# A ones-product per group in place of eight after the per-layer input embedding, and the inverse deviations of v computed on GpSimd

**Trace summary.** The page is one execution under the profiler, slowest core; times in us unless marked ns, Lnnn a source line. Parts: engine busy times, 40 slices in busy tenths (PEclk is TensorE's granted clock), DMA queues, the critical chain, the costliest instruction groups (busy, mean ns, idle before and its releaser), DMA issues.

```text
span 2582.2 us, 44292 instructions; the slowest of 8 cores (2572.8 to 2582.2 us)
## 1 busy us (share of the span) xinstructions
PE 2476.2 (96%) x14676; PEld 1374.2 (53%) x14676; DVE 1113.9 (43%) x2350; ACT 1045.2 (40%) x1949; POOL 674.9 (26%) x869
## 2 busy tenths in 40 slices
PE   6999999979999999999999999999798999999985
PEld 3666444445456664455566554445453666544543
DVE  3421721376763216235522654116675621442456
ACT  5312611348672126144522543124576412431344
POOL 0000400265650004013400431006465200310232
PEclk9999999989999999999999999999899999999998
DMA  9643444533555434445444644444345444444632
GB/s 201 111 80 67 81 78 68 87 75 65 94 90 89 75 67 81 78 84 93 83 75 86 107 76 81 74 74 85 67 92 80 86 74 74 74 82 74 137 61 83
DMA packets 72701, 218.75 MB, mean 85 GB/s; under 512 B 12672, under 2 KB 17184, under 8 KB 72448
## 3 DMA queue, kind: packets, MB, share of 16 engines
q0 software_dynamic: 52272, 187.78, 43.2%
q1 hardware_dynamic: 20208, 28.14, 4.0%
HBM read 386.34 MB, written 9.63 MB: 153 GB/s over the span
## 4 chain that ended last, share of the span: by engine, by line
PE 87%; DVE 4%; ACT 3%; issue 3%; DMA 1%; SPq 1%; POOL 1%; DVEq 0%; ACTq 0%; POOLq 0%
PE PS L1211 47%; PE PS L1221 23%; PE PS L1343 4%; PE PS L1354 4%; PE PS L1262 2%; PE PS L1302 1%; ACT L1377 1%; PE PS L1294 1%; PE PS L1364 1%; SPq L1937 1%; DMA XS<-xG 0%; DVE TB L1636 0%; DVE HS L1661 0%; PE PS L1245 0%; PE PS L1276 0%
## 5 line engine op out<-in xcount | busy, mean ns | idle before, releaser
L1211 PE MATMUL PS<-HS,RING 128*128 128x512 bf16 (+2 forms) x7040 | 1239.6, 338 | 6.3 <-DMA RING<-W 3.4
L1211 PEld LDWEIGHTS PS<-HS,RING 128*128 128x128 bf16 x7040 | 688.6, 98 | 549.5 <-issue 13.6
L1221 PE MATMUL PS<-HID,RING 128*128 128x512 bf16 (+2 forms) x3520 | 617.8, 338 | 0.0
L1852 POOL DMA_DIRECT2D RING<-W x352 | 191.8, 546 | 1484.3 <-PE PS L1211 895.3
L1608 DVE TENSOR_TENSOR HID<-TM,PS 128x512 bf16<-128x512 f32 (+2 forms) x440 | 256.0, 583 | 694.9 <-PE PS L1211 678.5
L1397 ACT ACTIVATE TM<-PS 128x512 f32<-128x512 f32 (+2 forms) x440 | 225.2, 514 | 752.6 <-PE PS L1211 749.0
L1221 PEld LDWEIGHTS PS<-HID,RING 128*128 128x128 bf16 x3520 | 344.4, 98 | 269.7
L1860 POOL TENSOR_TENSOR XS<-XS,TB 128x512 f32<-128x512 f32 (+2 forms) x300 | 309.1, 1046 | 237.5 <-DVE TB L1636 234.3
L1619 DVE TENSOR_TENSOR PS<-SQY,PS 128x512 f32<-128x512 bf16 (+2 forms) x180 | 106.2, 590 | 386.2 <-ACT SQY L1408 385.5
L1408 ACT ACTIVATE SQY<-PS 128x512 bf16<-128x512 f32 (+2 forms) x210 | 108.0, 515 | 396.5 <-PE PS L1221 370.4
L1661 DVE SCALAR_TENSOR_TENSOR HS<-XS,VECT,PS 128x512 bf16<-128x512 f32 (+2 forms) x320 | 187.5, 637 | 39.3 <-ACT PS L1430 38.9
(11 more groups left out here) (119 smaller groups left out, 1446.1 us busy)
## 6 DMA issues: line engine op xcount, KB each, us to landing
RING<-W POOLq DMA_DIRECT2D x352, 512.0 KB, 5.2
HID<-HID SPq DMA_DIRECT2D x128, 65.8 KB, 2.8
XS<-xG SPq DMA_DIRECT2D x12, 512.0 KB, 9.9
...
```

The costliest lines, as they stand in the source:

```text
L1211: ins = mm(pbank(st, 0, n), wtile(l, (name, j), s, (0 if kind == "Ug" else 1024) + k * 128), Hk(s, g, k), start=k == 0, stop=k == KC - 1)
L1221: ins = mm(pbank(st, 0, n), wtile(l, (name, u // 16), s, (u % 16) * 128), HJ(s, g, j), start=j == 0, stop=j == JC - 1)
L1852: eng.dma_start(out=dst[:, 0:SLOT], in_=Wd[l * NW + WPOS[key]]).then_inc(sem, 16)
```

**Old kernel.**

| what | value |
|---|---|
| time of three executions | 2588.06, 2590.26, 2841.36 us; median 2590.26 us |
| the profiled execution's own time | 2583.85 us |
| its span, slowest core (core 4) | 2582.2 us; the eight cores 2572.8 to 2582.2 us |
| mean granted TensorE clock, all cores | 0.986 to 0.988 |
| busy on core 4 | PE 2476.2 us (96%), DVE 1113.9 (43%), ACT 1045.2 (40%), POOL 674.9 (26%) |
| matmuls of line 1245 (`SY`) | 88 |
| GpSimd instructions | 869 |

**Task.**

```python
def rms_norm(x, g):
    return x * rsqrt(mean(x * x, axis=-1) + EPS) * g

def trunk_layer(x, p, ...):
    x = x + 0.5 * rms_norm(swiglu(rms_norm(x, f1_pre), ...), f1_post)      # U1, D1
    z = rms_norm(x, m_pre) @ w_in                                          # mixer, "I"
    ...
    v = layer_norm(gelu(b_v).reshape(n, t, 4, 128), b_lng, b_lnb)          # per head of 128
    y_b = gelu(b_u) * (chunk_spatial_mix(v, b_ws, b_bias))                 # chunks of 128 tokens
    ...
    x = x + rms_norm(concat(y_a, y_b, y_c) @ w_out, m_post)                # O
    x = x + 0.5 * rms_norm(swiglu(rms_norm(x, f2_pre), ...), f2_post)      # U2, D2
    gate = sigmoid(rms_norm(x, e_pre) @ e_wg)
    x = x + rms_norm(gate * (p @ e_wp), e_post)                            # embedding, "P"
```

**Change tried.** Two things are done. First, for the embedding stage of both halves of layer 0 and of half 0 of layer 1 (`gathered(ph)`, eight groups in all), the squares of y are summed as in the D and O stages: ACT writes the square of m=0 into the PSUM bank, DVE adds the other seven (`fo`), and PE does one ones-product on the last sum. That is 56 matmuls of line 1245 fewer and 56 DVE additions more. The last stage (layer 1, half 1) keeps its eight products a group. Second, `vrs` moves from DVE to GpSimd for all 18 pairs: nine DVE instructions go, ten GpSimd instructions come, with a wait after each of the first nine on a semaphore of GpSimd's own, and a wait for the sample chunk's `vn` where the buffers of the pair two before are reused. The planner's and the list's tables get durations for it (2.0 and 1.8 us).

```diff
+def gathered(ph):
+
+    return ph[1] == "P" and (ph[0] < L - 1 or ph[2] == 0)
...
+            if gathered(ph):
+                if m:
+                    P.put("dve", te + 1.6, ("fo", ph, g, m))
+                if m == KC - 1:
+                    P.put("pe", te + 3.2, ("SY", ph, g, m))
+                    P.ready[ph, g] = te + 3.6
...
-            P.put("dve", te + 1.6, ("vrs", ph, pi))
+            P.put("pool", te + 1.6, ("vrs", ph, pi))
...
+                if gathered(ph):
+                    pe.wait_ge(("fo", ph, g, m))
+                else:
+                    if m == 0:
+                        pe.wait_ge(*P.before[st])
+                    pe.wait_ge(("sy2", ph, g, m))
+                mm(sbank(ph, g), ONESB[:], SQY[buf["sy2", ph, g, m]][:, 0:n], start=m == 0 or gathered(ph), stop=m == KC - 1).then_inc(inc, 1)
...
-                dve.wait_ge(*[("vst", ph, c) for c in pair])
-                own(ts(out=VE, in0=MV[:, 0:w4, 1], scalar1=EPS, scalar2=None, op0=ALU.add))
-                own(ts(out=IT, in0=VE.bitcast(I32), scalar1=1, scalar2=None, op0=ALU.logical_shift_right))
-                own(ts(out=IT, in0=IT, scalar1=-1.0, scalar2=1597463007.0, op0=ALU.mult, op1=ALU.add))
-                cur = IT.bitcast(F32)
-                for it in range(2):
-                    own(stt(out=T4, in0=cur, scalar=-0.5, in1=cur, op0=ALU.mult, op1=ALU.mult))
-                    own(tt(out=T4, in0=T4, in1=VE, op=ALU.mult))
-                    ins = stt(out=RS, in0=T4, scalar=1.5, in1=cur, op0=ALU.add, op1=ALU.mult)
...
+                pool.wait_ge(*[("vst", ph, c) for c in pair])
+                no = pair_no(ph, pi)
+                if no >= 2 and any(chunk_list(pair_at(no - 2)[0][2])[c][3] for c in pair_at(no - 2)[1]):
+                    pool.wait_ge(("vn", pair_at(no - 2)[0]))
+                own(eng.tensor_scalar(out=VE, in0=MV[:, 0:w4, 1], scalar1=EPS, scalar2=None, op0=ALU.add))
+                own(eng.tensor_scalar(out=IT, in0=VE.bitcast(I32), scalar1=-0.5, scalar2=1597463007.0, op0=ALU.mult, op1=ALU.add))
+                cur = IT.bitcast(F32)
+                for it in range(2):
+                    own(eng.tensor_tensor(out=T4, in0=cur, in1=cur, op=ALU.mult))
+                    own(eng.tensor_tensor(out=T4, in0=T4, in1=VE, op=ALU.mult))
+                    own(eng.tensor_scalar(out=T4, in0=T4, scalar1=-0.5, scalar2=1.5, op0=ALU.mult, op1=ALU.add))
+                    ins = eng.tensor_tensor(out=RS, in0=T4, in1=cur, op=ALU.mult)
```

More of the change, by code:

```diff
@@ L460, in embed @@
             P.put("pool" if sy_pool(ph, m) else "act", te + 1.0, ("sy2", ph, g, m))
-            late.append(("SY", ph, g, m))
-            if len(late) > 2:
-                P.pe(late[-3], mm_us(GROUPS[s][late[-3][2]][1]))
-                if late[-3][3] == KC - 1:
-                    P.ready[ph, late[-3][2]] = P.clock + 0.2
-            if m == 0:
+            if gathered(ph):
[5 more added lines that the diff above has]
+                else:
+                    pass
+            else:
+                late.append(("SY", ph, g, m))
+                if len(late) > 2:
+                    P.pe(late[-3], mm_us(GROUPS[s][late[-3][2]][1]))
+                    if late[-3][3] == KC - 1:
+                        P.ready[ph, late[-3][2]] = P.clock + 0.2
+            if m == 0 and gathered(ph):
+                P.take(("sy2", ph, g, 0), SBANK[s][g], *[("t" if final else "h", ph, g, k) for k in range(KC)])
+            elif m == 0:
                 P.take(("SY", ph, g, 0), SBANK[s][g], *[("t" if final else "h", ph, g, k) for k in range(KC)])
         for i in (2, 1):
-            P.put("pe", P.clock + 3.6 - 0.4 * i, late[-i])
+            if late:
+                P.put("pe", P.clock + 3.6 - 0.4 * i, late[-i])
         for st in late[-2:]:
@@ L688 @@
 ACT_KINDS = ["silu", "sq", "yc", "LY", "xq", "LX", "tc", "avc", "bcp", "cvi", "cbq", "lnsq", "lnr", "lns", "gv", "gu", "th", "sy2", "pad", "padA"]
-DVE_KINDS = ["gmul", "fo", "t", "xf", "h", "glu", "fax", "lnm", "lnv", "vst", "vrs", "vap", "vn", "sps", "ya", "y2", "chs", "wsm",
+DVE_KINDS = ["gmul", "fo", "t", "xf", "h", "glu", "fax", "lnm", "lnv", "vst", "vap", "vn", "sps", "ya", "y2", "chs", "wsm",
              "pads", "xa", "yc"]
-POOL_KINDS = ["spe", "lna", "xa", "vap", "sy2", "hist2"]
+POOL_KINDS = ["spe", "lna", "xa", "vrs", "vap", "sy2", "hist2"]
 TABLES = {"silu": "s", "LY": "e", "LX": "e", "tc": "gs", "lnr": "e", "lns": "s", "gv": "g", "gu": "g", "th": "sg"}
@@ L717, in step_us @@
         return {"t": stt, "h": stt, "y2": stt, "xa": 0.155 + n / 600.0, "glu": stt + (0.8 if nsa else 0.0), "fax": tt + (0.3 if nsa else 0.0),
[L718 removed]
+                "lnm": 2 * tt + 0.3, "sps": stt + (0.25 if nsa else 0.0), "vst": 1.75, "vrs": 1.8, "vap": 1.5, "vn": 3.2, "chs": 3.0,
                 "wsm": 3.0, "pads": 0.6}.get(kind, tt)
     if e == "pool":
[L721 removed]
+        return {"vrs": 1.8, "W": 0.56, "hist": 2.3, "hist2": 2.4, "vap": 3.3}.get(kind, 0.2 + n / 463.0)
     return 0.1
@@ L1134, in assign @@
             elif kind == "sy2":
-                in_turn("SQY", NSQY, st, ("SY",) + key)
+                if gathered(key[0]) and key[2] < KC - 1:
+                    if key[2]:
+                        in_turn("SQY", NSQY, st, ("fo",) + key)
+                else:
+                    in_turn("SQY", NSQY, st, ("SY",) + key)
             elif kind == "xq":
@@ L1178, in build_program @@
     number()
-    sems = {k: es.enter_context(nc.semaphore("s_" + k)) for k in sorted({c[0] for c in count.values()} | {"d_out", "act_ln", "dve_own"})}
+    sems = {k: es.enter_context(nc.semaphore("s_" + k)) for k in sorted({c[0] for c in count.values()} | {"d_out", "act_ln", "dve_own", "pool_own"})}
     nout = [0]
@@ L1526, in scalar_program @@
                 n = GROUPS[s][g][1]
-                act.wait_ge(*prior[st])
                 act.wait_ge(("y2", ph, g, m))
-                eng.activation(out=SQY[buf[st]][:, 0:n], in_=Y(ph, g, m), func=AF.Square).then_inc(inc, 1)
+                if m == 0 and gathered(ph):
+                    act.wait_ge(*P.before[st])
+                    eng.activation(out=sbank(ph, g), in_=Y(ph, g, m), func=AF.Square).then_inc(inc, 1)
+                else:
+                    act.wait_ge(*prior[st])
+                    eng.activation(out=SQY[buf[st]][:, 0:n], in_=Y(ph, g, m), func=AF.Square).then_inc(inc, 1)
             elif kind == "pad":
@@ L1834, in pool_program, with own @@
         pool = Queue(eng, "pool", P, sems, count)
+        chain = [0]
+        def own(ins):
+            ins.then_inc(sems["pool_own"], 1)
+            chain[0] += 1
+            eng.wait_ge(sems["pool_own"], chain[0])
         for t, _, st in P.q["pool"]:
@@ L1860, in pool_program @@
                 eng.tensor_tensor(out=X(s, g, m), in0=X(s, g, m), in1=TB[buf["t", ph, g, m]][:, 0:n], op=ALU.add).then_inc(sem_of(st), 1)
+            elif kind == "vrs":
+                ph, pi = st[1:]
+                pair = pair_list(ph[2])[pi]
+                pb = pair_no(ph, pi) % 2
+                w4 = 4 * len(pair)
+                MV = MVt[:, pb * 16:pb * 16 + 16].rearrange("p (h s) -> p h s", s=2)
+                VE, IT, T4, RS = (x[:, pb * 8:pb * 8 + w4] for x in (VEt, ITt, T4t, RSt))
+                pool.wait_ge(*[("vst", ph, c) for c in pair])
[10 more added lines that the diff above has]
+                    ins = eng.tensor_tensor(out=RS, in0=T4, in1=cur, op=ALU.mult)
+                    if it == 0:
+                        own(ins)
+                    cur = RS
+                ins.then_inc(sem_of(st), 1)
             elif kind == "vap":
```

27 lines of the change are left out of this document (6 added, 21 removed).

**Estimate beforehand.** PE, with 87% of the chain that ends last, was taken as the bound. Products -8.4, additions +0.5, last stretch +0.2 and mixers +4.7 make -3.0 us, from the median 2590.26 to 2587; range 2576 to 2600.

**Outcome.** New time over old: 0.9981, so close to no change.

Over 20 executions each, the kernel before took 2590.51 us in the median and the changed one 2585.28. The ratio is 0.9981, with a 95% interval of 0.9973 to 0.9990: 4.9 us less, 2.6 to 7.0. It is a gain that can be measured and a small one. Executions in which one die ran at a lower clock (up to 3058 us, of both kernels) are left out of every ratio here.

The account below looks back on a forecast made before the run.

Parts of the forecast that it names:

- The mixers: Chains on GpSimd: +0.7 us layer 0 half 0, +2 layer 1 half 0, +1 each half 1; +4.7 together.
- the products: Embedding stages: ones-products removed from PE save 9.1 us, of which 8.4 count, on a PE without gaps.
- the last stretch: Layer 1's gathered 256-wide group: seven additions on DVE, which sets the pace; +0.2 us, bounds -0.75 and +2.
- The additions: Embedding stages: 56 additions fit DVE's empty slots, except a thin place where PE may wait for `y2`; +0.5 us.
- rival (c): DVE fills up in the embedding stages and PE waits for `y2`; +2.3 us, 2592.5; chance 0.11.
- The chain's price: Inverse deviation on GpSimd: ten instructions at 0.28 us each, 2.8 us a chain, bounds 2.0 and 4.1.
- rival (a): Mixers: GpSimd's chain is dearer, 3.7 us by the two-input ratio 1.84, kernel slower; +4.2 us, 2594.5; chance 0.22.
- Eight chains on the path: Mixers: eight chains stand in a row on the path, three in each half 0, one in each half 1.
- the point of decision at 3.2 us: Mixers: the price of a chain on GpSimd at which nothing is gained, with eight on the path.
- The sample chunk as the place: Half 0 mixers: its chain ends late on GpSimd; DVE's step starts +1.3 us in layer 0, adds may slow it 2.9.
- the simplest failure: Rest of the kernel: the order that the planner makes may have costs of its own, as the buffers' turns shift.

Follow-up runs that it names:

- sums-only kernel: The changed kernel with the inverse deviations back on DVE and the gathered squares kept; 0.9932 of the kernel before, 17.6 us less.
- shorter chain: The changed kernel in its own order with one Newton step instead of two in each inverse deviation on GpSimd; 0.9913 of the kernel before.
- moved table loads: The changed kernel with ScalarE's inverse root moved beside the other step using its table in both half-1 mixers; 0.9987 of the kernel before.

**Why the prediction was right, and where its steps were not.**

I predicted 2587 us and a gain of 3.0; it is 2585.28 and 4.9, in the range, on the side that was forecast. The mechanism is right in its two signs: the products are saved in full, and the chains cost PE time in the mixers. That the number fits is in part luck. The mixers' 4.7 us were added up for the order of before, which the changed kernel doesn't have. In that order layer 0's two mixers measured +13.5 us, where my sum has 1.7, and in the changed kernel's own order +5.5. And the terms as the two profiles measure them (-6.8 for the products, +7.4 for the mixers, -0.6 for the last stretch) add up to about nothing, not to -4.9; the difference isn't tied to a place.

- **The products (-8.4 us).** Right: 8.5 us in the sums-only kernel, stage for stage (3.1, 3.0, 2.3 against 3.05, 3.0, 2.3 foreseen). The distance between starts, and not the recorded 0.38 us, was the price. In the changed kernel it was 6.8 us, since the first stage lost 1.6 us to the clock, which I hadn't in the sum.
- **The additions (+0.5, and the last stretch +0.2).** PE's pause in the first stage grew from 1.99 to 2.21 us, 0.2 for my 0.5. The last stretch came out at -0.56, within its bounds, but a gain where I had a loss. Of rival (c)'s further waits next to nothing showed.
- **The chain's price (2.8 us).** The term that was mis-sized. From the first start to the last end it is 3.39, over the 3.2 that was to speak for rival (a), and 3.57 to the start of the normalisation, between the bounds of 2.0 and 4.1 and next to rival (a)'s 3.7. I had put 0.28 us on a step; it is 0.35, 0.20 of work and 0.15 of semaphore, where DVE has 0.27. Rival (a)'s reason was not right either: its ratio of 1.84 for two inputs is one of 512 columns; at 8 columns it is 0.20 to 0.17 us, and steps with one input cost the same. The Trainium skill, GPSIMD Engine Reference, section 4.1 Engine selection, says about two times slower with two inputs. The trace agrees with it at 512 columns (1.84 times) and not at 8 (1.2 times).
- **Eight chains on the path, the point of decision at 3.2 us.** Wrong. The shorter chain gave as much as twelve chains would, and a price of 3.57 us with 8 on the path would have made the kernel slower than before by my sum (-3.0 + 8 x 0.8 = +3.4 us). It wasn't slower, since the planner made another order for the new place. The sample chunk's step on DVE came not 1.3 us later within layer 0's mixer but 1.8 earlier (74.5 us into it, against 76.3).
- **The mixers (+4.7: 0.7, 2, 1, 1).** Measured +7.4: 0.3, -0.4, 5.3, 2.3. The step that failed is the walk with the old order of all else, and it failed twice. The changed kernel has another order: the two mixers of half 0 are together 2.8 us cheaper than my sum, and layer 0's half 1 takes 5.3 us where I had one late chain of 0.9, and 5.4 in the same order with all chains on DVE. And the walk was too cheap for the old order itself. The run with the order made for the sums and the chains on GpSimd has, in layer 0, the order of before with only the chains moved, which is close to what I walked through: its two mixers took 7.3 and 6.2 us more than with the chains on DVE, where my sum has 0.7 and 1.
- **The sample chunk as the place.** Right as the place of rival (a), and larger than foreseen: it holds the 5.1 and 4.2 us that two chains on DVE give back. DVE's step did recur slower beside the adds, in part: 2.64 us against 1.10, where I had taken half of the 2.9.
- **What I named as the simplest failure,** costs of the order that the planner makes, is what moved most: 10 us in a mixer without a changed instruction. I had given it no term and no chance.

Open: why layer 0's half 1 costs 5 us in the orders planned with chains on GpSimd. The rows show where PE waits, not which neighbour in the order makes it wait. The shorter chain takes 2.6 us of it, though all chains on DVE take nothing; the moved table loads do not, and the place of the layer-norm products was not tested by itself. Open too is the price of a better order for the whole: no version with both parts passed the sums alone (0.9932) without leaving work out, and the best with all parts but two chains on DVE (0.9947) is level with it.
